# One weight unit of an expert layer loaded by sixteen transfers of eight rows, in place of one of 128

## The chip, the core and the metric

The kernel runs on one core of a Trainium2 chip. The core has a matrix engine (TensorE, in the profile PE for its matmuls and PEld for its weight loads), a vector engine (DVE), a scalar engine (ACT), GpSimd (POOL) and a sequencer for transfers (SP, its queue SPq). Sixteen DMA engines carry data between the chip's memory and the core's on-chip memory, which has 128 partitions. The metric is the device time of one execution in microseconds (us); smaller is better.

## The reference, cut to what matters

Two residual layers over 256 tokens of width 1024, in float32. The first is attention and a dense SwiGLU, the second a recurrent block and a mixture of experts:

```python
def moe_swiglu(x, w_router, b_router, w1, w3, w2):
    t = x.reshape(b * s, d)                      # 256 x 1024
    logits = t @ w_router + b_router
    top_val, top_idx = lax.top_k(logits, 2)      # two of 8 experts for each token
    gates = ...                                  # softmax of the two, zero elsewhere
    for e in range(8):
        he = jax.nn.silu(t @ w1[e]) * (t @ w3[e])      # w1, w3: 1024 x 3584
        out = out + gates[:, e:e + 1] * (he @ w2[e])   # w2: 3584 x 1024
    return out
```

The change lies in how the first part of one expert's `w1` comes on chip. What is computed does not change.

## The kernel before, in words

The first 388 us or so are attention, the dense layer, the recurrent block and the router. Then come the eight experts, one after the other, sorted so that the ones with many tokens and the ones with few alternate; each is given three or two groups of 32 token slots (`groups = [3, 2, 3, 2, 3, 2, 3, 2]`).

The weights of an expert are 24 *units* (`N_BODY`) of 128 rows x 3584 floats, that is 14,336 bytes for each partition and 1,792 KB for a unit: eight of `w1` (`M_W1`), eight of `w3` (`M_W3`) and eight halves of strips of `w2` (`M_W2`). The units of all experts are numbered through: unit `g = 24 n + u`, 0 to 191. Unit 24 is the first `w1` unit of the second expert (n = 1).

The units pass through a ring of 11 buffers (`RING`; in the listings below `w_ring_85` to `w_ring_95`), unit g in buffer g mod 11. Per unit SP waits until TensorE has done with the unit that was 11 before it in the same buffer (`strips_past`, on four semaphores that TensorE's matmuls raise), takes the expert's number from a register to make the address, and issues the load on its queue; the load raises `ring_landed[slot]` by 16 when all of it has landed. Everything on SP is in order: a wait or an issue that takes long holds back all later units. TensorE in `landed(u)` waits for the count that `landing(n, u)` gives before the first matmul with that unit (line 1295 for `w1` and `w3`, line 1356 for `w2`). Between `w3` and `w2` it transposes the hidden rows (line 1308), which waits for DVE and ACT.

So there are two couplings: TensorE waits for a unit to land, and a unit is issued only when TensorE has released the buffer of the unit 11 before it. The line of SP that issues the loads is 578.

Of the kernel before, what the change touches and what calls it, by code (L numbers as in the profile page):

```python
# [15 lines left out]
P = 128  # L16
# [62 lines left out]
def encoder_trunk(nc, x, positions, norm_mix, norm_ffn, mla_w_in, mla_g_qa, mla_w_qb, mla_g_kva,  # L79
# [18 lines left out]
    LRU_HEADS, E = lru_w_gate_a.shape[1], moe_w1.shape[1]  # L98
# [65 lines left out]
    M_W1, M_W3, M_W2 = 0, KD, 2 * KD  # L164
    DOWNS = 2 * STRIPS
    N_BODY = 2 * KD + DOWNS
    RING = RAW_SLOTS * UNIT // EFF + HI_SLOTS * UNIT // EFF
# [10 lines left out]
    def slot_of(g):  # L178
        if g < N_ATT:
            return ATT_AT[g]  # L180
        return order[(g - N_ATT if g < N_PRE else g - N_ATT + KEPT) % RAW_SLOTS]
# [16 lines left out]
    def ring_loads(i, n):  # L198

        return (n - i + RING - 1) // RING  # L200
# [15 lines left out]
    ring_raw = [Region(nc, raw_region.base + i * EFF * 4, EFF * 4).take(f"w_ring{i}", [P, EFF]) for i in ring_place]  # L216
# [143 lines left out]
    with ctx:  # L360
        ps = ctx.enter_context(nc.psum_tensor("ps", [P, 8, BANK], F32))

        def sem(name):
            return ctx.enter_context(nc.semaphore(name))

        raw_landed = [sem(f"raw_landed{i}") for i in range(RAW_SLOTS)]
        ring_landed = [sem(f"ring_landed{i}") for i in range(RING)]
# [94 lines left out]
        def groups_of(n):  # L462
            return groups[n] if isinstance(n, int) and n < E else GROUPS
# [5 lines left out]
        def outs_before(n):  # L469

            return outs[n] if isinstance(n, int) else 2 * n + (outs[E] - 2 * E)

        def column(e):
            return slice(e, e + 1) if isinstance(e, int) else bass.ds(e, 1)

        def held(engine, value):

            return value if isinstance(value, int) else engine.snap(value)

        def past(u, many):  # L480

            return u + 1 + (many - 1) * ((u >= KD - 1) + (u >= 2 * KD - 1))

        def used_before(n):

            def first(n):
                return n * past(N_BODY - 1, GROUPS) - 2 * sum(GROUPS - g for g in groups[0:n])

            return first(n) if isinstance(n, int) and n <= E else n * past(N_BODY - 1, GROUPS) - 2 * sum(GROUPS - g for g in groups)

        def strips_past(engine, count):

            for j in range(STRIPS):
                engine.wait_ge(strip_used[j], count)
# [4 lines left out]
        def landing(n, u):  # L499

            if isinstance(n, int):
                g = n * N_BODY + u
                return g % RING, 16 * (g // RING + 1)
            i = u % RING
            return i, 16 * (ring_loads(i, E * N_BODY) + u // RING + 1)

        def again(u):

# [18 lines left out]
        def _(sp):  # L527
# [5 lines left out]
            for g, parts in enumerate(units):  # L533
# [14 lines left out]
                for c0, src in parts:  # L548
                    n, w = src.shape[1], src.shape[2]
                    dst = raw[slot_of(g)][:, c0:c0 + n * w].rearrange("p (k n) -> p k n", k=n)  # L550
                    sp.dma_start(dst, src).then_inc(raw_landed[slot_of(g)], 16)

            def body(n, e, extra):
                static = isinstance(n, int)
                base = held(sp, used_before(n))
                if static and n == 1:
                    sp.wait_ge(keys_sorted, 1)
                if static and n:
                    e = sp.value_load(order_i[0:1, SORTED_AT[n]:SORTED_AT[n] + 1], min_val=0, max_val=E - 1)
                one = column(e)  # L560
                w1, w3, w2 = (w[0, one] for w in (moe_w1, moe_w3, moe_w2))
                for u in range(N_BODY):
                    if u < 2 * KD:
                        w, k = (w1, w3)[u // KD], u % KD
                        src = w[:, k * P:(k + 1) * P, :].rearrange("o p n -> p o n")
                    else:
                        strip, half = (u - M_W2) // 2, (u - M_W2) % 2
                        src = w2[:, strip * PART:(strip + 1) * PART, :].rearrange("o (p r) n -> p o (r n)", p=P)
                        src = src[:, :, half * HALF_RUN:(half + 1) * HALF_RUN]
                    slot, _ = landing(n, u)  # L570
                    if static and n * N_BODY + u < RING:
                        sp.wait_ge(unit_used, ring_free[u])
                    elif static:
                        m, v = divmod(n * N_BODY + u - RING, N_BODY)
                        strips_past(sp, used_before(m) + past(v, groups_of(m)))
                    else:
                        strips_past(sp, base + past(u - RING, GROUPS) if u >= RING else base)
                    sp.dma_start(ring_raw[slot][:].rearrange("p (o n) -> p o n", o=1), src).then_inc(ring_landed[slot], 16)

            def store(passes):  # L580

# [5 lines left out]
            def store_again():  # L587
                sp.wait_ge(out_sem, 16 * TT)
                store(1 + OVERFLOWS)
                sp.wait_ge(out_sem, 2 * 16 * TT)  # L590

            experts(sp, body, None, lambda: store(1), store_again)
            sp.wait_ge(out_sem, 16 * TT)

# [148 lines left out]
        def _(pe):  # L743
# [484 lines left out]
            def body(n, e, extra):  # L1228
# [6 lines left out]
                def landed(u):  # L1235
                    slot, count = landing(n, u)
                    pe.wait_ge(ring_landed[slot], count if static else again_base[again(u)] + count)
                    return ring_raw[slot]
# [596 lines left out]
        def _(dve):  # L1835
# [536 lines left out]
            def select(e, c, shift):  # L2372

                for i in range(TT):
                    if shift is False:
                        ins = dve.tensor_scalar(sel[:, c, i, :], slot_ids[:, FALLING[e], :], sorted_rank[:, i, column(SORTED_AT[e])], None,
                                                ALU.is_equal)
                    else:
                        ins = dve.tensor_scalar(sel[:, c, i, :], slot_ids[:, 0, :], top_off[:, shift], rank[:, i, column(e)],
                                                ALU.add, ALU.is_equal)  # L2380
                    ins.then_inc(sel_ready, 1)
# [139 lines left out]
```

## Time and profile before

| | before |
|---|---|
| median of 3 runs (lowest, highest) | 1214.76 us (1213.46, 1214.77) |
| the profiled execution's own time | 1214.73 us |
| its span in the profile | 1213.0 us |
| PE busy | 1167.6 us, 96% of the span |
| DMA | 419.25 MB, mean 346 GB/s |
| loads of weight units by SP | 192, of 1792.0 KB each, median 34.6 us from issue to landing |

The span is the profile's window from the first to the last instruction, 1.7 us shorter than the execution's time. Busy shares are means over parts of the program that have different limits, so the stretches from 388 us on have to be read one by one. In the views by windows, "DMA share" is the mean busy share of the 16 DMA engines (slightly over 1 where a packet's time is counted in the window in which it began) and GB/s what they moved.

### The profile page before, as it was taken

The numbers are of one execution on the slowest core, as the hardware profiler recorded it, in microseconds if no ns is written. First come the engines' busy times: TensorE is split into PE (matmuls) and PEld (weight loads), VectorE is DVE, ScalarE is ACT, GpSimd is POOL, SyncE is SP. The second block draws the span as 40 slices with busy tenths as digits, with TensorE's granted clock in tenths as the row PEclk, the third lists the DMA queues.
The fourth block names the chain that finished last, engine by engine and source line by source line (L and its number), as shares of the span: only waits on it lengthen the run. The fifth ranks groups of instructions, "written<-read, shape, count | busy, mean of one in ns | idle before, by whom it ended". The sixth has DMA issues, their size and how long they took to land.

```text
span 1213.0 us, 24030 instructions
## 1 busy us (share of the span) xinstructions
PE 1167.6 (96%) x10764; PEld 650.5 (54%) x10765; DVE 351.4 (29%) x609; ACT 262.8 (22%) x396; POOL 58.6 (5%) x114
## 2 busy tenths in 40 slices
PE   8999999999999999999999999999998799999887
PEld 7888888888997444443334433334442233443232
DVE  6977776677995001001001100100100010010011
ACT  5785344335771000000000000000000000000000
POOL 5401300000001000000000000000000000000000
PEclk9999999999999999999999999999999999999999
DMA  7559665653159999999999999999999999999994
GB/s 242 182 174 319 210 197 182 200 178 135 62 198 424 413 409 363 399 427 424 427 423 427 425 425 424 428 424 426 424 427 423 427 425 425 424 428 423 427 426 178
DMA packets 72410, 419.25 MB, mean 346 GB/s; under 512 B 5298, under 2 KB 39727, under 8 KB 47728
## 3 DMA queue, kind: packets, MB, share of 16 engines
q1 hardware_dynamic: 70288, 414.21, 84.6%
q0 software_dynamic: 2016, 3.46, 0.8%
q8 instruction: 86, 1.41, 0.5%
q14 instruction: 20, 0.16, 0.0%
HBM read 417.45 MB, written 2.10 MB: 346 GB/s over the span
## 4 chain that ended last, share of the span: by engine, by line
PE 78%; DMA 17%; ACT 2%; DVE 2%; issue 1%; POOL 0%; SPq 0%; DVEq 0%; ACTq 0%
PE ps L1295 32%; DMA w_ring<-in_moe_w_dram 17%; PE ps L1356 16%; PE ps L1029 7%; PE ps L746 5%; PE ps L748 5%; PE ps L747 5%; PE ps L1034 3%; PE ps L1329 1%; ACT expert_h L1801 1%; PE ps L1308 1%; DMA residual<-in_x_dram 0%; PE ps L1275 0%; PE ps L867 0%; POOL head_rstd L656 0%
## 5 line engine op out<-in xcount | busy, mean ns | idle before, releaser
L1295 PE MATMUL ps<-w_ring,expert_in 128*32 128x512 f32 (+1 forms) x5120 | 488.1, 540 | 20.2 <-DMA w_ring<-in_moe_w_dram 18.7
L1295 PEld LDWEIGHTS ps<-w_ring,expert_in 128*32 128x32 f32 x5120 | 182.2, 110 | 319.1 <-issue 281.4
L1356 PE MATMUL ps<-w_ring,expert_h 128*32 128x512 f32 (+1 forms) x2688 | 246.4, 522 | 8.4 <-ACT expert_h L1801 5.3
L1356 PEld LDWEIGHTS ps<-w_ring,expert_h 128*32 128x32 f32 x2688 | 90.3, 110 | 155.4 <-issue 132.5
L1845 DVE TENSOR_TENSOR w_lo<-w_raw,w_hi 128x2048 fp32r<-128x2048 f32 (+2 forms) x63 | 127.5, 2050 | 35.8 <-ACT w_hi L1419 35.7
L1029 PE MATMUL ps<-act_both,w_hi 128*128 128x512 f32 x352 | 122.4, 396 | 0.0
L1419 ACT ACTIVATE w_hi<-w_raw 128x2048 fp32r<-128x2048 f32 (+2 forms) x62 | 104.5, 1716 | 4.6 <-DMA w_raw<-in_mla_w_kvb_dram 2.4
L2429 DVE TENSOR_TENSOR expert_h<-expert_h,ps 128x896 f32<-128x896 f32 x20 | 21.7, 1087 | 280.0 <-PE ps L1295 280.0
L1034 PE MATMUL ps<-act_both,w_lo 128*128 128x256 f32 x352 | 91.3, 280 | 0.0
L1801 ACT ACTIVATE expert_h<-ps 128x896 f32<-128x896 f32 x20 | 17.9, 918 | 269.1 <-PE ps L1308 269.1
L2390 DVE COPY slot_gate<-ps 128x2 f32<-128x2 f32 x8 | 1.3, 160 | 255.9 <-PE ps L1260 255.9
L1029 PEld LDWEIGHTS ps<-act_both,w_hi 128*128 128x128 f32 x352 | 63.7, 188 | 12.0
L1034 PEld LDWEIGHTS ps<-act_both,w_lo 128*128 128x128 f32 x352 | 66.3, 188 | 4.5 <-DVE act_both L1876 0.3
L1797 ACT ACTIVATE expert_h<-ps 128x896 f32<-128x896 f32 x20 | 18.2, 917 | 190.5 <-PE ps L1295 190.5
L1786 ACT ACTIVATE expert_in<-ps 128x384 f32<-128x384 f32 x8 | 3.9, 491 | 188.8 <-PE ps L1275 184.2
L2417 DVE TENSOR_TENSOR residual<-residual,ps 128x512 f32<-128x512 f32 x28 | 17.7, 683 | 79.6 <-PE ps L1336 43.6
L2369 DVE COPY expert_in<-ps 128x384 f32<-128x384 f32 x8 | 4.5, 558 | 122.1 <-PE ps L1275 119.1
L724 POOL DMA_INDIRECT fetched_rows<-normed_tokens,slot_token x7 | 7.1, 1015 | 645.2 <-DVE slot_token L2395 645.2
L746 PE MATMUL ps<-act_both,w_hi 128*128 128x256 f32 x128 | 36.3, 284 | 1.2 <-DVE act_both L1876 1.2
L747 PE MATMUL ps<-act_both,w_hi 128*128 128x256 f32 x128 | 36.2, 283 | 0.0
L748 PE MATMUL ps<-act_both,w_lo 128*128 128x256 f32 x128 | 36.2, 283 | 0.0
L746 PE MATMUL ps<-w_hi,ffn_h_hi 128*128 128x512 f32 x80 | 31.3, 391 | 0.0
(374 smaller groups left out, 1068.7 us busy)
## 6 DMA issues: line engine op xcount, KB each, us to landing
w_ring<-in_moe_w_dram SPq DMA_DIRECT2D x192, 1792.0 KB, 34.6
w_raw<-in_ffn_w_dram SPq DMA_DIRECT2D x33, 1024.0 KB, 5.4
w_raw<-in_lru_w_in_dram SPq DMA_DIRECT2D x8, 1024.0 KB, 5.2
w_raw<-in_mla_w_o_dram SPq DMA_DIRECT2D x4, 1024.0 KB, 4.8
w_raw<-in_lru_w_out_dram SPq DMA_DIRECT2D x4, 1024.0 KB, 4.9
w_raw<-in_mla_w_in_dram SPq DMA_DIRECT2D x8, 352.0 KB, 7.7
w_raw<-in_mla_w_qb_dram SPq DMA_DIRECT2D x4, 576.0 KB, 4.0
w_raw<-in_mla_w_kvb_dram SPq DMA_DIRECT2D x2, 1024.0 KB, 13.1
```

Source lines behind the costliest of these rows:

```text
L746: pe.matmul(dst, a[0], b[0], start=start, stop=False)
L747: pe.matmul(dst, a[0], b[1], start=False, stop=False)
L748: return pe.matmul(dst, a[1], b[0], start=False, stop=stop)
L1029: return pe.matmul(ps[:, bank, :].rearrange("p (j t) -> p j t", j=2), w[0], act_both[:, :, k * SEQ:(k + 1) * SEQ], start=k == 0, stop=k == ...
L1034: ins = pe.matmul(ps[:, bank, 0:SEQ], w[1], act_hi[:, k * SEQ:(k + 1) * SEQ], start=False, stop=False)
L1295: ins = pe.matmul(ps[j * STRIP:(j + 1) * STRIP, 2 * g + b, 0:wide], in_x[:, c, k, g * STRIP:(g + 1) * STRIP], w[:, j * PART + at:j * PART ...
L1356: return pe.matmul(ps[j * STRIP:(j + 1) * STRIP, 6 + block, 0:wide], hT[:, a:a + STRIP], w[:, c0:c0 + wide], start=strip == 0 and r == 0, ...
L1419: act.activation(w_hi[hi_slot(g)][:, 0:width[g]], raw[slot_of(g)][:, 0:width[g]], ACT.Copy).then_inc(hi_ready, 1)
L1797: act.activation(e_h[:, g * PART:(g + 1) * PART], group_sums(g), ACT.Silu).then_inc(silu_ready, 1)
L1801: act.activation(hT[:, g * PART:(g + 1) * PART], group_sums(g), ACT.Copy).then_inc(hT_ready, 1)
L1845: dve.tensor_tensor(w_lo[s][:, 0:w], raw[s][:, 0:w], w_hi[h][:, 0:w].bitcast(F32), ALU.subtract).then_inc(lo_ready, 1)
L2429: dve.tensor_tensor(h, h, group_sums(g), ALU.mult).then_inc(h_ready, 1)
```

## The change

One of the 192 units, unit 24, is no longer loaded by one transfer of 128 rows but by sixteen transfers of eight rows. The p-th of them takes rows p, p + 16, p + 32, ... p + 112, to the partitions of the same numbers. The waits for that buffer count sixteen landings of 16 for it in place of one, from this unit on. Everything else, the order of units included, stands as before.

```diff
+        FEW_UNIT, FEW = N_BODY + M_W1, 8
+        def transfers(g):
+            return P // FEW if g == FEW_UNIT else 1
+        def ring_transfers(i, n):
+            return sum(transfers(g) for g in range(i, n, RING))
...
-                return g % RING, 16 * (g // RING + 1)
+                return g % RING, 16 * ring_transfers(g % RING, g + 1)
...
-                    sp.dma_start(ring_raw[slot][:].rearrange("p (o n) -> p o n", o=1), src).then_inc(ring_landed[slot], 16)
+                    dst = ring_raw[slot][:].rearrange("p (o n) -> p o n", o=1)
+                    if static and n * N_BODY + u == FEW_UNIT:
+                        for p in range(P // FEW):
+                            sp.dma_start(dst[p::P // FEW], src[p::P // FEW]).then_inc(ring_landed[slot], 16)
+                    else:
+                        sp.dma_start(dst, src).then_inc(ring_landed[slot], 16)
```

On SP before, at the turn from the first expert to the second: `w_ring_86` is unit 23, the last of the first expert, `w_ring_87` to `w_ring_89` are units 24 to 26. Each ISA row is the register work and wait ahead of a load.

```order
L578 DMA w_ring_86<-in_moe_w_dram 128x3584 [waits strip_used2,strip_used3,strip_used1,strip_used0]
L559 TENSOR_LOAD order_i [waits keys_sorted]
L559 ISA x2
L578 ISA [waits strip_used2,strip_used3,strip_used1,strip_used0]
L578 DMA w_ring_87<-in_moe_w_dram 128x3584
L578 ISA [waits strip_used2,strip_used3,strip_used1,strip_used0]
L578 DMA w_ring_88<-in_moe_w_dram 128x3584
L578 ISA [waits strip_used2,strip_used3,strip_used1,strip_used0]
L578 DMA w_ring_89<-in_moe_w_dram 128x3584
```

In the changed program the line of the ordinary loads is 593, and that of the small ones 591. At the same place stands now (the first four and the last two of the sixteen are shown, then units 25 and 26):

```order
L591 ISA [waits strip_used2,strip_used3,strip_used1,strip_used0]
L591 DMA w_ring_87<-in_moe_w_dram 8x3584
L591 ISA
L591 DMA w_ring_87<-in_moe_w_dram 8x3584
L591 ISA
L591 DMA w_ring_87<-in_moe_w_dram 8x3584
L591 ISA
L591 DMA w_ring_87<-in_moe_w_dram 8x3584
```

```order
L591 DMA w_ring_87<-in_moe_w_dram 8x3584
L591 ISA
L591 DMA w_ring_87<-in_moe_w_dram 8x3584
L593 ISA [waits strip_used2,strip_used3,strip_used1,strip_used0]
L593 DMA w_ring_88<-in_moe_w_dram 128x3584
L593 ISA [waits strip_used2,strip_used3,strip_used1,strip_used0]
L593 DMA w_ring_89<-in_moe_w_dram 128x3584
```

Only the first of the sixteen waits; fifteen more loads, each with one more register row, stand ahead of unit 25 on SP. On TensorE, DVE, ACT and GpSimd the instructions of the eight experts stand as before; two register instructions are added on TensorE in the branch for tokens that do not fit, which is not entered here (192 loads, all of the eight experts).

## Rows read from the trace of the kernel before

**Rows 1.** The page: busy time by engine, GB/s in 40 slices, chain.
```profile
PE 1167.6 (96%) x10764; PEld 650.5 (54%) x10765; DVE 351.4 (29%) x609; ACT 262.8 (22%) x396; POOL 58.6 (5%) x114
...
GB/s 242 182 174 319 210 197 182 200 178 135 62 198 424 413 409 363 399 427 424 427 423 427 425 425 424 428 424 426 424 427 423 427 425 425 424 428 423 427 426 178
...
PE 78%; DMA 17%; ACT 2%; DVE 2%; issue 1%; POOL 0%; SPq 0%; DVEq 0%; ACTq 0%
```

**Rows 2.** The chain that ended last, in order of time: start, us, what.
```profile
464.52 27.30 PE ps L1356 x336
...
502.01 24.04 PE ps L1295 x254
...
738.91 41.25 DMA w_ring<-in_moe_w_dram
...
1148.05 43.49 DMA w_ring<-in_moe_w_dram
1191.58 3.64 PE ps L1356 x32
```

**Rows 3.** Windows: us, busy by engine, clock, DMA share, GB/s.
```profile
452.00:506.00 54.00, 53.77 (x625) 25.44 (x621) 4.96 (x9) 4.19 (x6) 0.00 (x0) 1.00 0.95 374
506.00:1186.00 680.00, 650.30 (x6991) 255.14 (x6987) 49.45 (x106) 39.03 (x49) 5.97 (x6) 1.00 1.01 426
```

**Rows 4.** Windows around 470 us, the same columns.
```profile
469.00:470.00 1.00, 1.00 (x19) 0.47 (x12) 0.00 (x0) 0.00 (x0) 0.00 (x0) 1.00 0.17 72
470.00:470.50 0.50, 0.50 (x8) 0.16 (x4) 0.00 (x0) 0.00 (x0) 0.00 (x0) 1.00 0.00 0
470.50:471.00 0.50, 0.50 (x10) 0.19 (x6) 0.00 (x0) 0.00 (x0) 0.00 (x0) 1.00 0.00 0
471.00:471.50 0.50, 0.50 (x12) 0.23 (x8) 0.00 (x0) 0.00 (x0) 0.00 (x0) 1.00 1.96 373
```

**Rows 5.** SP's timeline, issues of units 24, 25, 26, 27 and 33: start, us.
```profile
452.81 0.36 SPq L578 DMA_DIRECT2D w_ring<-in_moe_w_dram  x1
...
457.31 0.34 SPq L578 DMA_DIRECT2D w_ring<-in_moe_w_dram  x1
...
461.82 0.33 SPq L578 DMA_DIRECT2D w_ring<-in_moe_w_dram  x1
...
470.10 0.33 SPq L578 DMA_DIRECT2D w_ring<-in_moe_w_dram  x1
...
498.29 0.33 SPq L578 DMA_DIRECT2D w_ring<-in_moe_w_dram  x1
```

**Rows 6.** Line 578, unit 23, then unit 27: issue and landing.
```profile
L578 SPq DMA_DIRECT2D w_ring<-in_moe_w_dram x1: 328/328/328, 448.1 to 448.1; - x1
...
DMA to landing us min/median/max: 8.9/8.9/8.9
...
L578 SPq DMA_DIRECT2D w_ring<-in_moe_w_dram x1: 332/332/332, 470.1 to 470.1; - x1
...
DMA to landing us min/median/max: 7.8/7.8/7.8
```

**Rows 7.** By line, issues of transfers: ns min/median/max; all units' landing; four in a row.
```profile
L578 SPq DMA_DIRECT2D w_ring<-in_moe_w_dram x192: 327/333/5558, 326.1 to 1156.6; - x192
...
DMA to landing us min/median/max: 7.8/34.6/44.6
...
374.97 1.76 SPq L578 DMA_DIRECT2D w_ring<-in_moe_w_dram  x4
...
L724 POOL DMA_INDIRECT fetched_rows<-normed_tokens,slot_token x7: 987/992/1129, 426.8 to 1033.3; - x7
```

**Rows 8.** Windows at the end of the weight stream, columns as in Rows 3.
```profile
1184.00:1186.00 2.00, 2.00 (x24) 0.54 (x20) 0.76 (x3) 0.00 (x0) 0.00 (x0) 1.00 1.01 430
...
1190.00:1192.00 2.00, 1.79 (x20) 0.32 (x16) 0.00 (x0) 0.00 (x0) 0.00 (x0) 1.00 0.52 216
...
1194.00:1196.00 2.00, 2.00 (x14) 0.62 (x7) 0.00 (x0) 0.00 (x0) 0.00 (x0) 1.00 0.50 215
...
1198.00:1200.00 2.00, 2.00 (x14) 0.44 (x17) 0.00 (x0) 0.00 (x0) 0.00 (x0) 1.00 0.09 36
1200.00:1202.00 2.00, 2.00 (x24) 0.65 (x20) 0.00 (x0) 0.00 (x0) 0.00 (x0) 1.00 0.00 0
```

**Rows 9.** The page's DMA queues: packets, MB, share of 16 engines.
```profile
q8 instruction: 86, 1.41, 0.5%
```

More of the change, by code:

```diff
@@ L502, in landing @@
                 g = n * N_BODY + u
-                return g % RING, 16 * (g // RING + 1)
+                return g % RING, 16 * ring_transfers(g % RING, g + 1)
             i = u % RING
-            return i, 16 * (ring_loads(i, E * N_BODY) + u // RING + 1)
+            return i, 16 * (ring_transfers(i, E * N_BODY) + u // RING + 1)
         def again(u):
```

## The prediction

> **What bounds the kernel now.** I read the page first: PE is busy 96% of the span, and from the eighteenth slice on the DMA engines move a flat 423 to 428 GB/s, slice after slice [rows 1]. A rate that flat says that the weight stream is at its ceiling, whatever PE's share says. The chain shows how the two stand to each other [rows 2]: it stays on PE from the start of the experts to 739 us, and only then does it begin to pass through loads of weight units (17% of the span, [rows 1]); near the end it is a load of 43.49 us followed by PE work on what landed. So the stream is behind PE in the middle, and it sets the end. What moves the end is when the last unit lands, about 1200 us, where the last window with traffic closes [rows 8].
>
> But the place of the change is not in the flat part. In 452 to 506 us the engines moved 374 GB/s, in 506 to 1186 us 426 GB/s [rows 3]. That is 12% less, or 54 x (1 - 374/426) = 6.6 us in which an engine did nothing. There PE is the slower one: busy 53.77 of 54 us, it releases buffers late, and SP has nothing to issue. The clearest place is 470 us: SP issued unit 26 at 461.82 and unit 27 only at 470.10 [rows 5], and from 470.0 to 471.0 us the sixteen engines moved 0 GB/s [rows 4]. All of them were empty at once. Unit 24 was issued at 452.81, 17 us ahead of that hole.
>
> The third thing to see is the end [rows 8]. The DMA share falls from 1.01 to about 0.5 by 1190 us, stays there, and goes to zero by 1200 us: half of the engines finish some 8 to 10 us ahead of the other half. So one half of the engines carries more than the other. The instruction fetches would fit (86 packets, 0.5% of sixteen engines over 1213 us, that is 97 us of engine time or 12 us each if eight engines do them all [rows 9]), but no row names the engines.
>
> **The change, part by part.** First the units of cost. At 426 GB/s one engine of sixteen moves 26.6 GB/s, so a row of 14,336 bytes takes 0.54 us and the eight rows of a unit 4.31 us. An ordinary unit's 128 rows go evenly over the sixteen engines, eight each (all of them are busy in the flat part).
>
> *Where the small transfers run.* The trace of before has no eight-row load on SP's queue. The bounds: spread over all sixteen engines nothing changes in the engines' load; on eight engines, one row of each transfer to each, these carry sixteen rows of unit 24 (8.62 us) and the other eight none; all on one engine would be 128 x 0.54 = 69 us there. I take eight, since a transfer over sixteen engines gave each whole rows. The Trainium skill says the same ("DMA: Bandwidth & Descriptors", section on why a DMA increments its semaphore by 16: the number of engines is the largest up to 16 that divides the slowest dimension, and they are the lowest-numbered ones), and its rule "Use all 16 engines" speaks against this change; by it, without idle time, the end would come 4.31 us later, a rival below. No run here shows it yet.
>
> *The eight engines that get more: +4.31 us, hidden.* Unit 23 was issued at 448.1 and landed 8.9 us later, at 457.0 on the last engine [rows 6]. Back to back from there: unit 24 until 457.0 + 8.62 = 465.7, unit 25 until 470.0, unit 26 until 474.3, unit 27 until 478.6. In before unit 27 landed at 470.10 + 7.8 = 477.9 [rows 6], so 4.31 us have shrunk to 0.7, eaten by the hole at 470. What is late next? Unit 33 was issued at 498.29 [rows 5], and with the shortest time from issue to landing, 7.8 us [rows 7], it can't land ahead of 506.1. Six units of 4.31 us lie from unit 27 to 33, so unit 27 may land as late as 506.1 - 25.9 = 480.2 and nothing after 506 us is later. 478.6 is inside that. PE does not notice in between: it takes up unit 24 at 502.01 [rows 2], 36 us after 465.7. Cost: 0. If that cover were gone, these eight engines would be late by 4.31 us, and if they are the half that ends at 1190 us, the end would still not move.
>
> *The eight engines that get less: -4.31 us, wasted.* They are through with unit 24 at once and go to units 25 and 26. But unit 27 waits for SP, SP for PE, and at 470 us the engines were empty anyhow: an engine that is empty 4 us sooner is idle 4 us longer. From unit 27 on they start each unit when it is issued, as before. Gain: 0.
>
> *Fifteen more issues on SP.* An issue takes 0.33 us at the median, and four ordinary ones in a row took 1.76 us, 0.44 apiece [rows 7]. Sixteen are some 7 us with their register rows, so the last goes out at about 460, and unit 25 at 460 in place of 457.31; unit 26 keeps its 461.82 [rows 5]. Behind them on SP stand only units 25 and on. How dear may an issue be before it shows? Unit 25 must go out by 480.2 - 2 x 4.31 - 7.8 = 463.8, so 11.0 us for sixteen, 0.69 us each. The bounds for an eight-row issue: 0.33 us from below; from above 0.99 us, the median of the dearest kind of issue, GpSimd's indirect one [rows 7] (the 5.56 us maximum on SP is a wait for a long queue, and here only two units are in flight). I take 0.44, since it is the same instruction on the same queue. At 0.99 us unit 25 would go out at 468.6, unit 27 land at 485.0, 4.8 us over the mark, on all engines: 1219.5.
>
> *Waits on PE.* The counts waited for change, their number doesn't. Cost 0.
>
> Sum: 0 on the profiled execution's own 1214.73 us, which is 0.03 under the median of the runs shown; forecast **1214.7 us**.
>
> **The rivals.**
> - *Relief that lasts* (faster): the half that ends last is the one with no row of unit 24, and keeps the 4.31 us to the end; the other half has 8 to 10 us to give [rows 8]. Then the last landing and the end move by 4.31: 1210.4. For it speaks that the load is uneven at the end and that the end is set by the late half. Against it that no engine can bring a lead through the hole at 470 us [rows 4]. It decides for this rival if unit 27 goes out earlier than 470.10.
> - *Dear issues* (slower): above 0.69 us apiece SP holds back units 25 to 27 on all engines, up to 1219.5 at 0.99 us. For it: eight-row issues are not in the trace. Against: the two kinds on SP (ordinary, and four in a row) stay under 0.45.
> - *Narrow doors* (slower): the eight rows of a small transfer are written at the same time to partitions sixteen apart. If two engines had to share each way into the on-chip memory, the rows would take 1.08 us, unit 24 17.2 us, until 474.2; unit 27 would land at 487.2, 7.0 us over the mark, on those eight engines only. If they are the half that ends at 1190 us, that still ends at 1197 and costs nothing; if they are the late half, 1221.7. The Trainium skill has such a rule ("SBUF — State Buffer", section on the DMA port swizzle: bits of the partition's number choose one of sixteen ports, and by its table partitions p, p + 16, ... p + 112 reach four of them). No row of before shows such a sharing.
> - *Extra rows that last* (slower): the eight engines with sixteen rows are the late half, and keep the 4.31 us to the end: 1219.0. For it: the end is set by the late half. Against: the 2.3 us between 477.9 and 480.2, and before them the hole at 470, are idle time that takes it up.
> - *One engine takes all* (slower): it would be through at 457.0 + 69 = 526, PE would stand from 502 on, and the engine would be 526 + 9 x 4.31 - 506.1 = 59 us late at unit 33: some 1265 to 1275.
> - *The change does nothing to the engines* (sixteen each, after all): 1214.7, the forecast's own time.
>
> **How the numbers follow.** A measurement of this kernel tells 0.2% (2.4 us) from no change. Forecast with the cases that end at the same time (sixteen engines; narrow doors on the early half): 0.80. Relief that lasts: 0.08. Dear issues 0.05, extra rows that last 0.03, narrow doors on the late half 0.03, one engine 0.01. So faster 0.08, same 0.80, slower 0.12. The range goes from the lower edge of no change, 1212.3, to the upper bound of an issue's price, 1219.5; it leaves out the relief, the late half's doors and the one engine, 0.12 together.
>
> **What the profile of the changed kernel would show.** Right: the sixteen issues on SP take 6 to 9 us from 452.8 on; in 457 to 465 us the DMA share falls towards one half at times; unit 27 is issued within some tenths of 470.1 and lands by 480; from 506 us on 426 GB/s as before; the chain first meets a load near 739 us; the end has the same step, down to half by 1190 and to zero by 1200 us. Wrong: an issue of over 0.7 us; unit 27 or 33 issued elsewhere than at 470 and 498 us; a PE wait for the ring ahead of 700 us; a step at the end that is narrower with an earlier end (relief), or a longer time at half rate behind 470 us (narrow doors). It would be wrong above all if PE released its buffers earlier in 461 to 470 us than this trace shows, for then the hole that swallows both the cost and the gain would be gone.

## The result, and the profile after

The changed kernel takes 1220.81 us (median of five runs, 1218.35 to 1222.31), the kernel before in the same rounds 1213.66 us (1213.46 to 1214.77). The ratio is 1.0054, 95% interval 1.0043 to 1.0064: slower by 6.6 us (5.2 to 7.8). The forecast was 1214.7 us and "no change" with a chance of 0.80. The profiled execution took 1219.64 us with a span of 1217.9, 4.9 more than before.

The page after, the rows that answer to [rows 1]: busy time of PE, GB/s in 40 slices, the chain's shares.

```profile
PE 1167.8 (96%) x10764; PEld 651.8 (54%) x10765; DVE 351.6 (29%) x609; ACT 262.5 (22%) x396; POOL 58.5 (5%) x114
...
GB/s 245 189 175 319 213 178 203 177 203 108 61 232 416 418 393 273 427 424 426 425 425 425 425 424 427 426 425 424 426 425 424 426 426 425 424 427 425 425 426 182
...
PE 75%; DMA 20%; ACT 2%; DVE 2%; issue 1%; POOL 0%; SPq 0%; DVEq 0%; ACTq 0%
```

PE's work is the same to 0.2 us. One slice stands out: the sixteenth (457 to 487 us), 273 in place of 363 GB/s. The chain has 20% of transfers in place of 17%. TensorE waits longer for units, as the groups by line say (busy, mean ns, idle time before and what ended it). First the row after, then the same row before, where the line was 1295:

```profile
L1310 PE MATMUL ps<-w_ring,expert_in 128*32 128x512 f32 (+1 forms) x5120 | 488.9, 540 | 25.2 <-DMA w_ring<-in_moe_w_dram 23.6 <-issue 1.4
...
L1295 PE MATMUL ps<-w_ring,expert_in 128*32 128x512 f32 (+1 forms) x5120 | 488.1, 540 | 20.2 <-DMA w_ring<-in_moe_w_dram 18.7 <-issue 1.4
```

23.6 - 18.7 = 4.9 us, the whole difference of the spans. The chain that ended last shows where (start, us, what): it meets its first load at 704 us, not at 739 [rows 2], and the last load ends 4.9 us later.

```profile
704.39 33.41 DMA w_ring<-in_moe_w_dram
741.41 43.58 DMA w_ring<-in_moe_w_dram
...
1153.44 43.00 DMA w_ring<-in_moe_w_dram
1196.48 3.64 PE ps L1371 x32
```

Yet nothing went wrong at 704 us. The windows (us, busy by engine, clock, DMA share, GB/s), first the two that answer to [rows 3], then pieces of the first:

```profile
452.00:506.00 54.00, 53.76 (x626) 25.34 (x621) 4.97 (x9) 4.19 (x6) 0.00 (x0) 1.00 0.90 328
506.00:1186.00 680.00, 645.37 (x6941) 254.92 (x6935) 46.17 (x100) 39.03 (x49) 5.95 (x6) 1.00 1.01 425
...
456.00:458.00 2.00, 2.00 (x28) 0.84 (x24) 0.00 (x0) 0.00 (x0) 0.00 (x0) 1.00 0.54 115
460.00:462.00 2.00, 2.00 (x23) 1.38 (x15) 1.58 (x2) 0.17 (x1) 0.00 (x0) 1.00 0.55 116
468.00:470.00 2.00, 2.00 (x28) 0.95 (x24) 0.00 (x0) 0.00 (x0) 0.00 (x0) 1.00 1.03 143
470.00:472.00 2.00, 2.00 (x28) 0.87 (x24) 0.00 (x0) 0.00 (x0) 0.00 (x0) 1.00 0.81 129
474.00:476.00 2.00, 2.00 (x28) 0.94 (x24) 0.00 (x0) 0.00 (x0) 0.00 (x0) 1.00 0.98 410
```

From 506 us on the stream flows as before (425 for 426 GB/s). In 452 to 506 us it moved 328 for 374 GB/s: 54 x 46 / 426 = 5.8 us of full stream that are missing. These windows are read by two columns together. At 456 us half of the engines are busy, and they move 115 GB/s: at 26.6 GB/s each, eight would move 213, so a busy engine runs at about half its pace. At 468 us all sixteen are busy and move 143 GB/s, a third of what busy engines move elsewhere. The hole at 470 us [rows 4] is gone: it is filled with slow rows. Single records of rows in the trace say the same: 1.0 to 1.1 us for 44 of the 68 rows that began in 456 to 464 us (0.62 to 0.86 us for nearly all others), 1.65 us for the median at 468 us, 0.54 us again from 473 us.

SP's rows (line, ns min/median/max, first and last start), the sixteen small loads and then units 25, 27 and 33, with their time from issue to landing:

```profile
L591 SPq DMA_DIRECT2D w_ring<-in_moe_w_dram x16: 584/584/768, 452.0 to 463.9; - x16
...
L593 SPq DMA_DIRECT2D w_ring<-in_moe_w_dram x1: 360/360/360, 464.8 to 464.8; - x1
DMA to landing us min/median/max: 13.2/13.2/13.2
...
L593 SPq DMA_DIRECT2D w_ring<-in_moe_w_dram x1: 333/333/333, 469.3 to 469.3; - x1
DMA to landing us min/median/max: 17.3/17.3/17.3
...
L593 SPq DMA_DIRECT2D w_ring<-in_moe_w_dram x1: 333/333/333, 497.5 to 497.5; - x1
DMA to landing us min/median/max: 14.8/14.8/14.8
```

One issue takes 0.58 us, and with its register rows they follow at 0.79 us ((463.9 - 452.05) / 15). Unit 25 goes out 7.5 us later than before. Unit 27 goes out at 469.3 (this execution runs 0.77 us ahead of that before, from 375 us on) and lands 17.3 us later, at 486.6, where 7.8 us had done [rows 6]. On the engine that was first it landed at 483.5, so both halves of the engines are late. Unit 33 takes 14.8 us to 512.3; in the kernel before it took 10.5 us, to 508.8:

```profile
L578 SPq DMA_DIRECT2D w_ring<-in_moe_w_dram x1: 333/333/333, 498.3 to 498.3; - x1
...
DMA to landing us min/median/max: 10.5/10.5/10.5
```

The end of the stream answers to [rows 8]:

```profile
1190.00:1192.00 2.00, 2.00 (x24) 0.65 (x20) 0.00 (x0) 0.00 (x0) 0.00 (x0) 1.00 0.96 409
...
1194.00:1196.00 2.00, 2.00 (x24) 0.48 (x16) 0.00 (x0) 0.00 (x0) 0.00 (x0) 1.00 0.57 244
...
1200.00:1202.00 2.00, 2.00 (x9) 0.99 (x6) 0.00 (x0) 0.00 (x0) 0.00 (x0) 1.00 0.50 215
1202.00:1204.00 2.00, 2.00 (x9) 0.60 (x11) 0.00 (x0) 0.00 (x0) 0.00 (x0) 1.00 0.17 72
1204.00:1206.00 2.00, 2.00 (x24) 0.65 (x20) 0.00 (x0) 0.00 (x0) 0.00 (x0) 1.00 0.00 0
```

The same step to one half, with both of its edges some 4 to 5 us later.

### The profile page after: what moved, and what is told of

It reads as the page before. It is cut to its first block, busy times and chain, and to the rows that moved or that the text cites. A ratio compares the mean times of both kernels' runs of the same rounds, so it can differ in the third digit from the quotient of the medians.

```text
span 1217.9 us, 24074 instructions
## 1 busy us (share of the span) xinstructions
PE 1167.8 (96%) x10764; PEld 651.8 (54%) x10765; DVE 351.6 (29%) x609; ACT 262.5 (22%) x396; POOL 58.5 (5%) x114
## 3 DMA queue, kind: packets, MB, share of 16 engines
q8 instruction: 86, 1.41, 0.5%
## 4 chain that ended last, share of the span: by engine, by line
PE 75%; DMA 20%; ACT 2%; DVE 2%; issue 1%; POOL 0%; SPq 0%; DVEq 0%; ACTq 0%
PE ps L1310 30%; DMA w_ring<-in_moe_w_dram 19%; PE ps L1371 15%; PE ps L1044 7%; PE ps L761 5%; PE ps L763 5%; PE ps L762 5%; PE ps L1049 3%; PE ps L1344 1%; ACT expert_h L1816 1%; PE ps L1323 0%; DMA residual<-in_x_dram 0%; PE ps L1290 0%; PE ps L882 0%; POOL head_rstd L671 0%
## 5 line engine op out<-in xcount | busy, mean ns | idle before, releaser
L1310 PE MATMUL ps<-w_ring,expert_in 128*32 128x512 f32 (+1 forms) x5120 | 488.9, 540 | 25.2 <-DMA w_ring<-in_moe_w_dram 23.6
```

Of the source, the lines that this page charges most:

```text
L1310: ins = pe.matmul(ps[j * STRIP:(j + 1) * STRIP, 2 * g + b, 0:wide], in_x[:, c, k, g * STRIP:(g + 1) * STRIP], w[:, j * PART + at:j * PART ...
```

## The experiments

Three things differ from the prediction: the rows are slow, the issues are dear, and SP is held for 12 us. The theories to be told apart were that the slow rows cost the time (**narrow doors**: engines that write at one time to partitions that share a way into the on-chip memory), that the issues cost it (**dear issues**), and that it is the eight engines' extra rows or the mere number of transfers. Each kernel differs from the changed one in the loop of line 591 or in the unit. The edits are shown without the counts of landings (`.then_inc`, `transfers`), which go with them. What was measured is given as the ratio to the kernel before, with its 95% interval, and the loss in us that follows from it.

### The same unit in other pieces

Rows four partitions apart in place of sixteen; the four rounds p // 4 take 32 partitions each:

```diff
-    sp.dma_start(dst[p::P // FEW], src[p::P // FEW])
+    at = slice(p // 4 * 32 + p % 4, p // 4 * 32 + 32, 4)
+    sp.dma_start(dst[at], src[at])
```

> Unit 24 again by sixteen transfers of eight rows, but the eight are four partitions apart (0, 4, ... 28 and so on) in place of sixteen. Theory, shared ways in: in the changed kernel a row took about 1.08 us between 456 and 464 us, twice the 0.54 us of an ordinary one, because partitions sixteen apart share ways into the on-chip memory; four apart they do not, a row takes 0.54 us, and only the issues remain (16 x 0.79 us = 12.7 us, unit 25 out at 465 in place of 457): unit 27 lands by 481.2, 1.0 us over the mark of 480.2, so 1213.5 to 1215.5 us. Rival, issues alone: the price of sixteen issues makes the whole loss, so 1219 to 1222 us as in the changed kernel. Rival, eight engines are slow as such, whatever the partitions: rows at 1.08 us again and 1219 to 1222 us.

Measured: 1.0020 (1.0011 to 1.0030), 2.4 us: somewhat more than expected, and far less than either rival. SP's rows, the issues and unit 27:

```profile
L592 SPq DMA_DIRECT2D w_ring<-in_moe_w_dram x16: 644/644/837, 452.1 to 464.9; - x16
...
L594 SPq DMA_DIRECT2D w_ring<-in_moe_w_dram x1: 333/333/333, 469.4 to 469.4; - x1
DMA to landing us min/median/max: 13.0/13.0/13.0
```

The issues are dearer still (0.85 us apart), and yet over half of the loss is gone: most rows took 0.54 to 0.73 us, and unit 27 lands at 482.4. So the distance of the partitions makes most of the slow rows. That the rest is the dear issues is argued: unit 25 went out at 465.87 and landed 7.5 us later.

Sixteen transfers of all 128 partitions, 224 columns each:

```diff
-    sp.dma_start(dst[p::P // FEW], src[p::P // FEW])
+    at = slice(p * 224, (p + 1) * 224)
+    sp.dma_start(dst[:, :, at], src[:, :, at])
```

> Unit 24 by sixteen transfers of all 128 partitions, each 224 of the 3584 columns, so sixteen issues but sixteen engines and no shared way. Theory, an issue is dear (0.79 us) because it has eight rows: here it costs 0.33 to 0.45 us, unit 25 goes out by 461, and the time is that of the kernel before, 1213.5 to 1215 us. Rival, any of sixteen issues in a row costs 0.79 us: unit 25 at 465, unit 27 some 1 us over the mark, up to 1215.5 us. Rival, splitting a unit is dear in itself (its sixteen landings): 1219 us and more.

Measured: 0.9995 (0.9986 to 1.0004). SP's issues took 332 ns and were 0.52 us apart; unit 25 went out at 463.27, in an execution that ran 2 us behind the profiled one of the kernel before, and unit 27 landed 8.8 us after its issue. Sixteen transfers and 8 us of SP cost nothing here, so neither the number of landings nor the hold as such is the cause.

Eight neighbouring rows for each transfer:

```diff
-    sp.dma_start(dst[p::P // FEW], src[p::P // FEW])
+    at = slice(p * FEW, (p + 1) * FEW)
+    sp.dma_start(dst[at], src[at])
```

> Unit 24 by sixteen transfers of eight neighbouring rows (0 to 7, 8 to 15 and so on). Theory, shared ways into the on-chip memory: eight neighbouring partitions share still fewer ways than eight that are sixteen apart (rows there took 1.08 us, four apart mostly 0.54 to 0.7 us), so a row takes about 2.15 us and the unit some 34 us, until about 491; unit 27 lands some 24 us over the mark of 480.2 on the eight engines, and the time is 1225 to 1240 us. Rival, the rows that lie sixteen apart in the chip's main memory are read slowly: neighbouring rows are read fast, so as four apart, 1215 to 1218 us.

Measured: 1.0052 (1.0022 to 1.0081), as much as the change itself, by another road. The median, 1218.53 us, is far under the 1225 to 1240 us of the theory and just over the 1215 to 1218 us of the rival. SP's row:

```profile
L592 SPq DMA_DIRECT2D w_ring<-in_moe_w_dram x16: 276/277/368, 451.8 to 458.8; - x16
```

Two windows, ahead of unit 25 and beside it:

```profile
456.00:458.00 2.00, 2.00 (x27) 0.79 (x20) 0.16 (x1) 0.00 (x0) 0.00 (x0) 1.00 0.49 158
...
464.00:466.00 2.00, 2.00 (x24) 0.77 (x20) 0.00 (x0) 0.27 (x1) 0.00 (x0) 1.00 0.95 179
```

The issues are cheap (0.28 us), so eight rows don't make them dear, but steps do. Alone, the rows took mostly 0.60 to 0.75 us; from 460 us on, beside unit 25, all sixteen engines were busy at less than half of their pace, with rows of mostly 1.05 to 1.25 us. Unit 27 landed at 486.3 on the last engine and at 479.8 on the first. That slow rows come in when another unit moves beside them was not in either theory as it stood.

Only rows 0 to 63 in small transfers (eight, four apart), and the other 64 rows in one transfer:

```diff
-    for p in range(P // FEW):
-        sp.dma_start(dst[p::P // FEW], src[p::P // FEW])
+    for p in range(P // FEW // 2):
+        at = slice(p // 4 * 32 + p % 4, p // 4 * 32 + 32, 4)
+        sp.dma_start(dst[at], src[at])
+    sp.dma_start(dst[P // 2:], src[P // 2:])
```

> Unit 24 with its rows 0 to 63 by eight transfers of eight rows four apart, and rows 64 to 127 by one transfer of 64: nine issues in place of sixteen. Theory, what is left with four apart (ratio 1.002) is the price of the issues, 0.8 us each, which held unit 25 back to 465.9: eight of them are 6.4 us, unit 25 goes out by 460 and unit 27 at 470, so no loss, 0.999 to 1.001 of the kernel before. Rival, the loss comes from eight engines carrying more than the others: half of it stays, 1.001 or more.

Measured: 1.0006 (0.9997 to 1.0015), no loss that can be told. Here too the engines ran at half pace for a while, but unit 27 landed at 481.8, 1.5 us over the mark:

```profile
464.00:466.00 2.00, 1.77 (x20) 0.79 (x22) 0.00 (x0) 1.36 (x2) 0.00 (x0) 1.00 0.97 208
```

### The same pieces in another place

Unit 48, in the flat part, and unit 12, in the first expert, ahead of the hole (`M_W1`, 0, is the place of an expert's first `w1` unit):

```diff
-    FEW_UNIT, FEW = N_BODY + M_W1, 8
+    FEW_UNIT, FEW = 2 * N_BODY + M_W1, 8     # unit 48; for unit 12: M_W1 + 12, 8
```

> Not unit 24 but unit 48, the first of the third expert, by sixteen transfers of eight rows four partitions apart. There some 25 us of loads are queued, so the issues (12.7 us) hide and no engine is ever empty. Theory, relief lasts where no idle time follows: the eight engines without a row of the unit are the late half, their last landing comes 4.3 us earlier and that of the early half, which has 8 us to give, 4.3 us later: 1209 to 1210.5 us, and the step at the end of the stream is nearly gone. Rival, the eight that get more are the late half: 1217 to 1219 us. Rival, it makes no difference: 1213.7 us.

Measured: 1.0067 (1.0053 to 1.0081), 8.2 us for the form that cost 2.4 at unit 24. The median, 1222.93 us, lies over all three expectations; none had a stretch at half pace. One window of the middle and four of the end:

```profile
576.00:578.00 2.00, 2.00 (x24) 1.12 (x20) 0.46 (x1) 0.49 (x1) 0.00 (x0) 1.00 1.02 208
...
1200.00:1202.00 2.00, 2.00 (x24) 0.45 (x16) 0.00 (x0) 0.00 (x0) 0.00 (x0) 1.00 0.49 202
...
1204.00:1206.00 2.00, 2.00 (x20) 0.39 (x12) 0.00 (x0) 0.00 (x0) 0.00 (x0) 1.00 0.12 50
1206.00:1208.00 2.00, 2.00 (x9) 1.02 (x6) 0.00 (x0) 0.00 (x0) 0.00 (x0) 1.00 0.13 57
1208.00:1210.00 2.00, 2.00 (x9) 0.58 (x11) 0.00 (x0) 0.00 (x0) 0.00 (x0) 1.00 0.13 57
```

From 570 to 584 us all sixteen engines are busy and move half of what they move before and after. Then the end has a second step that the kernel before lacks: a share of 0.12 to 0.13, two engines of sixteen, for the last 6 us. The last unit landed on two engines at 1210.8 and 1210.9 us and on the other fourteen by 1204.4. So two of the eight loaded engines belong to the late half, and these two decide.

> As the run with unit 48 four apart, but sixteen apart as in the changed kernel. Theory, shared ways: eight engines take 17 us for the unit in place of 4.3, 13 us more than the early half of the engines can give (8 to 9 us), and slow the others meanwhile: 1214 to 1220 us, 5 to 10 us above the run four apart. Rival, partitions make no difference and the loss of the changed kernel is the price of its issues: the same as four apart, 1209 to 1210.5 us.

Measured: 1.0138 (1.0119 to 1.0157), 17 us: more than expected, but 8.6 us above the form four apart, inside the 5 to 10 us of the theory. The engines moved 165 to 172 GB/s at 568 and 576 us, and PE stood still for 6.4 us.

> Unit 48, where the queue is long, by sixteen transfers of all 128 partitions with 224 columns each. Theory, splitting as such is harmless, and what made unit 48 dear in the runs with eight rows (1.0067 and 1.0138) is where the rows go and which engines carry them: 0.999 to 1.002. Rival, each landing makes its engine pause (rows took 1.08 us there even four apart, on all engines): sixteen pauses of half a microsecond on every engine, 8 us, 1.005 or more.

Unit 48 by columns: 1.0017 (1.0008 to 1.0026), 2.1 us. No half pace; 413 in place of 426 GB/s over 556 to 606 us (1.5 us of stream), with one issue that SP held for 3.58 us.

> Unit 48 by eight transfers of sixteen neighbouring rows, one row for each of the sixteen engines, so the load of the engines is even and the issues are ordinary ones. Theory, shared ways: sixteen neighbouring partitions share a quarter of the ways, a row takes about 2.1 us, the unit 17 us in place of 4.3 on all engines: 1.009 to 1.012. Rival, a pause at each landing alone: 8 rows of 1.08 us, 4.3 us more, 1.0035. Rival, only uneven load and dear issues cost anything: 1.000.

Unit 48 by eight transfers of sixteen neighbouring rows (`at = slice(p * 16, (p + 1) * 16)`): 1.0066 (1.0052 to 1.0079), between the theory and its rivals. The engines were loaded evenly, and issues cost 0.32 us; still the rows took about 0.9 to 1.04 us in 567 to 578 us:

```profile
568.00:570.00 2.00, 2.00 (x24) 0.57 (x20) 0.00 (x0) 0.00 (x0) 0.00 (x0) 1.00 1.00 230
```

So uneven load is not needed for the loss either.

> The sixteen transfers, four partitions apart, at unit 12. Theory of the mark: unit 27 landed at 482.4 with this form at unit 24; the 2.6 us of idle time between units 12 and 26 come off that, so it lands by 480, inside the mark of 480.2: a ratio of 1.000. Rival, the cost is that of the form, wherever it stands: 1.0020, as at unit 24.

Measured: 1.0000 (0.9991 to 1.0009). Two windows of it:

```profile
396.00:452.00 56.00, 56.00 (x688) 25.60 (x684) 0.83 (x8) 3.91 (x4) 1.13 (x1) 1.00 0.94 383
452.00:506.00 54.00, 53.77 (x629) 25.40 (x624) 4.97 (x9) 4.19 (x6) 0.00 (x0) 1.00 1.00 407
```

Unit 27 landed 9.1 us after its issue at 469.28. The kernel before has 374 GB/s in the second stretch [rows 3], and in the first:

```profile
396.00:452.00 56.00, 56.00 (x688) 25.46 (x684) 0.83 (x8) 3.91 (x4) 1.13 (x1) 1.00 1.00 410
```

56 x 27 / 426 = 3.5 us are lost in the first stretch, and 54 x 33 / 426 = 4.2 us come back in the second, out of its idle time. The same form costs 2.4 us at unit 24 and 8.2 us at unit 48: the place decides.

> The sixteen transfers, sixteen partitions apart, at unit 12, a unit of the first expert. Theory of the mark: from unit 12 to unit 26 the kernel before takes 62.95 us from last landing to last landing (407.49 to 470.44), 2.6 us more than fourteen units of 4.31 us. These 2.6 us come off the lateness of unit 27 in the changed kernel (486.6 in place of 477.9), so unit 27 lands at about 484.0, 3.8 us over the mark of 480.2: a ratio near 1.003. Rival, the slow transfers cost their own lateness wherever they stand: 1.0054, as at unit 24.

Measured: 1.0060 (1.0046 to 1.0074), 7.3 us, not the 3.8 us of the expectation. Unit 27 landed not at 484.0 but at 488.2 on the last engine, with 480.0 on the first: fifteen units on, the engines still stood 8.2 us apart (1.5 us in the kernel before), and unit 12 itself was through 24.6 us after its first issue, against 22.0 us at unit 24. The lateness was mis-sized; the mark held, as 488.2 is 8.2 us over it, within the interval of the loss (5.6 to 9.0 us).

### Which side makes the rows slow

Source sixteen apart, destination neighbouring, and the reverse:

```diff
-    sp.dma_start(dst[p::P // FEW], src[p::P // FEW])
+    sp.dma_start(dst[p * FEW:(p + 1) * FEW], src[p::P // FEW])     # to neighbouring partitions
+    sp.dma_start(dst[p::P // FEW], src[p * FEW:(p + 1) * FEW])     # from neighbouring rows
```

> Unit 24 by sixteen transfers of eight rows that are read sixteen apart from memory and written to eight neighbouring partitions. The rows of w1 of this unit thereby stand in another order, so this part of the product is another one. If the stepped partitions on the chip make the rows of unit 24 slow and their issues dear: rows of 0.6 to 0.75 us while unit 24 moves alone, as in the adjacent form, issues of about 0.28 us, and a ratio of 1.003 to 1.006. If the stepped rows in memory do it: rows of 1.08 us and 115 to 130 GB/s, as in the changed kernel, issues of 0.58 us, and a ratio near 1.0054.

> Unit 24 by sixteen transfers of eight neighbouring rows of memory that are written to eight partitions sixteen apart. The rows of w1 of this unit thereby stand in another order, so this part of the product is another one. If the stepped partitions on the chip make the rows slow and the issues dear: rows of 1.08 us and 115 to 130 GB/s while unit 24 moves alone, issues of 0.58 us, a ratio near 1.0054. If the stepped rows in memory do it: rows of 0.6 to 0.75 us, issues of 0.28 us, a ratio of 1.003 to 1.006.

Measured: 1.0092 (1.0068 to 1.0115) and 1.0043 (1.0026 to 1.0060). SP's issues in the kernel that writes to neighbouring partitions, then in the one that reads neighbouring rows:

```profile
L591 SPq DMA_DIRECT2D w_ring<-in_moe_w_dram x16: 276/277/368, 451.4 to 458.3; - x16
```

```profile
L591 SPq DMA_DIRECT2D w_ring<-in_moe_w_dram x16: 584/584/768, 452.4 to 464.3; - x16
```

A window of each, while unit 24 moves alone, in the same order:

```profile
456.00:458.00 2.00, 2.00 (x24) 0.79 (x20) 0.66 (x1) 0.00 (x0) 0.00 (x0) 1.00 0.47 129
```

```profile
460.00:462.00 2.00, 2.00 (x23) 1.10 (x13) 1.58 (x2) 0.00 (x0) 0.00 (x0) 1.00 0.56 116
```

The price of an issue goes with the stepped destination alone, to the nanosecond: 584 with it, 277 without. The rows are split. With the stepped destination they go in turns of 1.0 to 1.1 and 0.65 to 0.8 us, as in the changed kernel; with the stepped source alone they take 0.81 us, where neighbouring on both sides gave 0.63. So the destination makes most of it and the source some. That the first of the two kernels is the slowest form at unit 24, with rows of mostly 1.26 to 1.41 us beside unit 25, neither theory had said.

### Where the rows go

If the loaded engines are slow because they write where other engines write, only half of the partitions can do that beside unit 49. Unit 48, half of it, by eight transfers four apart; the other half of the unit is left out:

```diff
-    for p in range(P // FEW):
-        sp.dma_start(dst[p::P // FEW], src[p::P // FEW])
+    for p in range(P // FEW // 2):
+        at = slice(p // 4 * 32 + p % 4, p // 4 * 32 + 32, 4)     # upper half: 64 + both ends
+        sp.dma_start(dst[at], src[at])                           # third: src[p * FEW:(p + 1) * FEW]
```

> Unit 48, only its partitions 0 to 63, by eight transfers of eight rows four apart; the rows of partitions 64 to 127 are left out, so the product uses what the buffer held there. Theory of shared ways: an ordinary load has each engine write partitions of its own, the small transfers bring the eight loaded engines to partitions 64 to 127 too, and there they share with the other eight engines that have gone on to unit 49. Here they stay below 64: rows of 0.54 us, no half rate anywhere, a ratio of 1.000 or a little under. Rival, one row per engine and transfer slows everything beside it, wherever the rows go: 200 to 230 GB/s for 7 us or so, a ratio near 1.003.

> Unit 48, only its partitions 64 to 127, by eight transfers of eight rows four apart; the rows of partitions 0 to 63 are left out, so the product uses what the buffer held there. Theory of shared ways: all eight rows of each loaded engine and the eight rows of unit 49 on the other engines take 1.08 us, 200 to 230 GB/s for about 8.6 us, the loaded engines 4.3 us late from then on: a ratio of 1.0035. Rival, it does not matter where the rows go: like the lower half, a ratio near 1.003 in both.

> As the lower half (partitions 0 to 63 of unit 48, the others left out), but each transfer reads eight neighbouring rows of memory, so the rows of the unit stand in another order too. If only the ways into the on-chip memory count: as the lower half, rows of 0.54 us and 1.000. If the memory side counts: another rate than the lower half's, slower if neighbouring rows collide (200 to 230 GB/s), faster if rows four apart did.

Measured: lower half 0.9993 (0.9983 to 1.0004), upper half 1.0036 (1.0020 to 1.0052), lower half from neighbouring rows 0.9991 (0.9980 to 1.0002). Windows of the lower half (its second row is followed by that of the lower half from neighbouring rows and that of the kernel before), then of the upper:

```profile
570.00:572.00 2.00, 2.00 (x24) 0.63 (x20) 0.00 (x0) 0.00 (x0) 0.00 (x0) 1.00 0.98 416
...
556.00:606.00 50.00, 50.00 (x488) 17.69 (x484) 4.27 (x10) 1.18 (x2) 0.00 (x0) 1.00 1.01 425
556.00:606.00 50.00, 50.00 (x488) 17.78 (x484) 4.27 (x10) 1.18 (x2) 0.00 (x0) 1.00 1.01 426
556.00:606.00 50.00, 50.00 (x488) 17.70 (x484) 4.27 (x10) 1.18 (x2) 0.00 (x0) 1.00 1.01 426
```

```profile
570.00:572.00 2.00, 2.00 (x24) 0.58 (x20) 0.00 (x0) 0.00 (x0) 0.00 (x0) 1.00 1.05 215
...
556.00:606.00 50.00, 50.00 (x487) 17.67 (x480) 4.27 (x10) 1.18 (x2) 0.00 (x0) 1.00 1.01 375
```

Same number of transfers, same form, same bytes, same place; only 64 is added to the partition, and with it to the row of memory. Both kernels move half a unit less than the one before, 2.2 us of the stream, so the loss of either by itself may be understated by about that; the 5.2 us between the two are what the place makes. To the lower half no stretch is slow (425 GB/s over 50 us), whichever rows of memory are read. To the upper half all sixteen engines run at half pace, with rows of 1.07 to 1.12 us, from 566 to 577 us. This settles the half pace as far as it was tried: it depends on where the rows go. (Rows 64 to 127 of memory written to the lower half were not run; ordinary units read them at 0.54 us each.) The Trainium skill has both halves of the mechanism. Its page "SBUF — State Buffer" (section on the DMA port swizzle) lets bits 2 to 4 and bit 6 of the partition's number choose one of sixteen ports, and "DMA: Bandwidth & Descriptors" (section on the descriptor swizzle) has each engine of a 128-partition transfer write one port of its own, the first eight engines the partitions below 64. By these, if the small transfers run on the first eight engines, as the prediction took it, they keep to the ports of these eight with the lower half and go to the ports of the other eight with the upper half; the runs agree, with 416 against 215 GB/s. What they leave over: half pace lasted some 11 us with the upper half, where eight rows of 1.08 us make 8.6, and at four apart with all 128 rows 14 us.

## Why the prediction was wrong, by its steps

**Units of cost, and eight engines.** Right. Rows of undisturbed units take 0.54 us. The semaphore of unit 24's buffer had nine updates for each small transfer (144 in all), eight of them for eight engines and one that follows each issue, where an ordinary load has sixteen; and the DMA share stands near one half while unit 24 moves alone.

**"The eight engines that get more: +4.31 us, hidden."** This step failed, in one number: the rows of unit 24 were put at 0.54 us, and with that unit 24 at 8.6 us. They took up to 1.12 us alone and up to 1.68 us beside unit 25, and unit 24 was through at 474.0, not at 465.7. The frame around the number held, but for 1.5 us. The mark said that unit 27 may land by 480.2 us, with its issue at 470.10, and that what goes over it is lost. Moved with the issue of unit 27 in each run (the column-wise one, for instance, issued it at 472.14, so its mark is 482.2), the mark comes out within the interval of the loss in all runs ahead of the flat part. The last column is the loss of the profiled execution itself, its span less 1213.0 us, moved likewise:

| kernel | unit 27 lands, last engine | over its mark | measured loss (95%) | same execution |
|---|---|---|---|---|
| the change | 486.6 | 7.2 us | 6.6 us (5.2 to 7.8) | 5.7 |
| four apart | 482.4 | 2.9 | 2.4 (1.3 to 3.6) | 1.4 |
| columns | 480.9 | -1.3 | -0.6 (-1.7 to 0.5) | -0.4 |
| neighbouring | 486.3 | 7.1 | 6.3 (2.7 to 9.8) | 5.5 |
| half | 481.8 | 1.5 | 0.7 (-0.4 to 1.8) | 0.2 |
| to neighbouring | 487.2 | 8.4 | 11.2 (8.3 to 14.0) | 7.2 |
| from neighbouring | 486.9 | 7.0 | 5.2 (3.2 to 7.3) | 5.4 |
| unit 12, sixteen apart | 488.2 | 8.2 | 7.3 (5.6 to 9.0) | 6.8 |
| unit 12, four apart | 478.4 | -1.0 | 0.0 (-1.1 to 1.1) | -0.7 |

Against the same execution the mark takes 1.2 to 1.6 us too much in each of the seven that go over it. It was set too early: it gives unit 33 the shortest time to landing, 7.8 us, and in the kernel before unit 33 took 10.5. A second reading was too generous as well: "6.6 us in which an engine did nothing". The DMA share of that row is 0.95 where the flat part has 1.01 [rows 3], so the engines were idle for 54 x 0.06 = 3.2 us, and the rest of the 6.6 us was packets that moved fewer bytes in their time. The sum does not use it.

**"The eight engines that get less: wasted."** Not so much wasted as eaten: they went on to unit 25 early, but unit 25 came out 7.5 us late and then crawled at the pace of the doors. The first engine landed unit 27 at 483.5, where before the first did at 476.4. No relief anywhere, as said.

**"Fifteen more issues on SP."** The price was mis-sized: 0.44 us was chosen, 0.79 us measured, inside the bounds (0.33 to 0.99) but over the 0.69 that the text named as the point where it shows. By the prediction's own rule unit 25 had to go out by 463.8 (463.0 in this execution, which runs 0.77 us ahead) and went out at 464.8: 1.8 us by itself. The form four apart shows this price nearly alone, 465.87 against a limit of 463.1, 2.8 us, and lost 2.4. Argued, not shown: in the change itself the two prices overlap, and the doors are the larger (7.2 us over the mark).

**Waits on PE.** None ahead of 506 us, as said (53.76 us busy of 54).

**The rivals.** Two came true at once. *Narrow doors*, chance 0.03 with the late half and counted as no change with the early one, named 1.08 us for a row, unit 24 until 474.2, unit 27 at 487.2 and 1221.7 us; measured were 1.08 for most rows while unit 24 moved alone, 474.0, 486.6 and 1220.81. That these agree so closely is in part luck: a third of the rows were faster while unit 24 moved alone, and those beside unit 25 took up to 1.68 us. What it had wrong is "on those eight engines only": both halves were late, since the shared ways hold back the engines of unit 25 too. The error was to give it so little because no row of before showed such a sharing, though the prediction named the rule and priced it. No row could: by the Trainium skill's page "DMA: Bandwidth & Descriptors" (section on the descriptor swizzle) an ordinary load has no two engines at one port, so its rows don't bear on the question. *Dear issues* added its part. *Relief that lasts* and *extra rows that last* were not seen at unit 24; at unit 12 the lateness of some engines did last (8.2 us between the first and the last, over fifteen units).

## What to carry to other kernels

A transfer that is cut up is priced by where each engine's rows land, not by its bytes: check whether engines that move at the same time, those of the next transfer too, write partitions that the ordinary transfer keeps apart. A hole in the stream swallows a delay up to a mark that can be worked out before (the later issue that waits for its own release, less the units between at full rate); one form cost 0, 2.4 and 8.2 us at three places. And a rival that the trace cannot bear on because the situation never arises in it is not unlikely for that.

## What the runs showed of the hardware

- An issue on SP cost 584 ns where eight rows go to partitions sixteen apart, 644 at four apart, 277 to eight neighbouring partitions, 333 to all 128 (at unit 12 it was 563 sixteen apart and 623 four apart). It does not depend on the step of the source.
- Neighbouring rows on both sides took mostly 0.60 to 0.75 us alone, though by the port rule of "SBUF — State Buffer" in the Trainium skill (section on the DMA port swizzle) eight such partitions have two ports, which would make four times 0.54, 2.15 us, if the engines kept in step (an estimate). That they fall out of step over several transfers would fit and was not tried.
- A stepped source alone made rows slower (0.81 against 0.63 us, to neighbouring partitions), and made no difference to rows four apart in the lower half. Why is open.
- In the changed kernel all sixteen engines took 1.65 us for a row at 468 us, three times 0.54, and not the eight loaded ones alone. Sharing by two does not give that; why is open.
- Of the eight engines that the small transfers use, two belong to those that end the weight stream last (at unit 48 four apart, a share of 0.12 to 0.13 for the last 6 us).
